# Conformer convolution block on eight cores: fewer split weight chunks, more taps on ScalarE, norm totals on VectorE

### Which function is being tuned?

```
hn = rmsnorm(x, norm_g)
a, b, gate = split(hn @ w_in, 3)            # w_in: 1024 x 6144
v = causal_dwconv(a * sigmoid(b), w_dw) + b_dw
v = silu(layernorm(v, ln_g, ln_b))          # mean and variance over the 2048 channels
x = x + (v * silu(gate)) @ w_out            # w_out: 2048 x 1024
out = rmsnorm(x, final_g)
```

### Which lines change?

- Full chunks are now G0 to G12 and the nine B blocks 0, 1, 2, 4, 6, 8, 10, 12, 14 (22 of 48); the seven other B, all A and the three late gates are split. Low parts of A blocks from 2 on come by DMA (14), those of A0, A1, seven B and G13 by VectorE, and those of G14, G15 and output chunks 0 and 1 by GpSimd, the first of them ahead of the power and three behind it.
- ScalarE multiplies 14 taps of each block, VectorE 17; GpSimd has 7 adds for each block instead of 6. Pair 0 is done block by block.
- `LOOK` is 6 (was 4), `RAW` 10 (was 6), `SPLIT` 5 (was 7), the budgets 3.7 (were 3.4).
- The shift comes from the first pair alone, and two pairs are centred afterwards.
- Sums over the first seven pairs and their squares are kept by VectorE (`add_total`, 28 instructions of 256 columns) in the two PSUM halves of `mean_bc` and `sq_bc`; TensorE then takes one matmul for each, and the last pair's four.
- In the head, 24 matmuls of ones run ahead of the sums of x, the last piece of x is folded by itself, and `h` is made ahead of the first low parts, of which three chunks instead of four are prepared in front.
- `y`'s low parts of blocks 0 to 8 lie where `h` was and the others where `h_lo` was; blocks 8 and 9 are groups of their own. `RSTD_AT` is (1, 4); the output projection waits for each bank's drain by itself; high and low parts of the output chunks have a new order (`OUT_AFTER_Y`).

```diff
-FULL_CHUNKS = (0, 1)
-FULL_GATES = tuple(range(6, 16))
-ACT_TAPS = 12
-DVE_TAPS = TAPS - ACT_TAPS
-ADDS = ACT_TAPS // 2
-ACT_STEP, DVE_STEP = 3.4, 3.4
-LOOK = 4
-RAW, SPLIT, PROD, PACC, SQ, UBANKS = 6, 7, 4, 6, 4, 4
-LO_BY_DMA = tuple(range(6, 3 * BLOCKS, 2))
+ACT_TAPS = (14,) * 8
+DVE_TAPS = tuple(TAPS - taps for taps in ACT_TAPS)
+ADDS = tuple(taps // 2 for taps in ACT_TAPS)
+ACT_STEP, DVE_STEP = 3.7, 3.7
+LOOK = 6
+HEAD_SPLITS = 3
+RAW, SPLIT, PROD, PACC, SQ, UBANKS = 10, 5, 4, 6, 4, 4
+LO_BY_DMA_FROM = 2
+SPLIT_B = (3, 5, 7, 9, 11, 13, 15)
 LATE = 3
-RSTD_AT = 1, 1
-OUT_FIRST = 3
-SHIFT_PAIRS = 2
-CENTER_PAIRS = 3
+RSTD_AT = 1, 4
+POOL_LO = 2
+SHIFT_PAIRS = 1
+CENTER_PAIRS = 2
 MERGE_AT = 8
-Y_GROUPS = [(0, 1), (1, 2)] + [(c, c + 2) for c in range(2, BLOCKS, 2)]
+TOTAL_PAIRS = 7
+TOTALS_AT = (12, 16, 20)
+SQUARES_AT = (1, 3, 5)
+Y_GROUPS = [(0, 1), (1, 2)] + [(c, c + 2) for c in range(2, 8, 2)] + [(8, 9), (9, 10)] + [(c, c + 2) for c in range(10, BLOCKS, 2)]
 LAST_K = 4
-Y_LO_1 = 10
-X_BC_K = 3
+Y_LO_1 = 9
+WARM = 9, 5, 5, 4, 1
+X_BC_K = 4
...
+def is_full(i):
+    if i >= N_IN:
+        return False
+    if i >= N_IN - LATE:
+        return False
+    kind, blk = ORDER[i]
+    return kind == PART_G or kind == PART_B and blk not in SPLIT_B
...
+def lo_by_pool(i):
+    return N_IN - LATE < i < N_IN + POOL_LO
...
+OUT_AFTER_Y = [(2,), (3,), (4, 5), (6, 7), (8, 9), (10,), (11,), (12, 13), (14, 15), ()]
...
+            products(ACT_UNTIL[N_IN - LATE - 1], 2 * len(COUPLES))
+            for i in range(N_IN - LATE, N_IN):
+                make_hi(i)
             drain(N_IN - LATE - 1)
-            products(ACT_UNTIL[N_IN - LATE - 1], 2 * ACT_TAPS * PAIRS)
             for p in range(PAIRS):
                 if SQUARE_STEP[p] >= N_IN - LATE:
                     square(p)
-            make_hi(N_IN + 1)
-            act.wait_ge(square_used, PAIRS)
+            for k in range(POOL_LO):
+                make_hi(N_IN + k)
+            act.wait_ge(sums_done, 1)
...
+            def add_total(total, all_of, piece, c, done):
+
+                if c == 0:
+                    nc.vector.tensor_scalar(total, piece, 1.0, None, op0=ALU.mult).then_inc(done, 1)
+                    return
+                dve.wait_ge(done, c)
+                nc.vector.tensor_tensor(total if c < 2 * TOTAL_PAIRS - 1 else all_of[:, :], total, piece, ALU.add)\
+                  .then_inc(done, 1)
...
-            for i in range(LOOK):
+            dve.wait_ge(x_bc, 1)
+            for n in range(X_PIECES):
+                dve.wait_ge(x_gained, KX * (n + 1))
+                to, piece = (part(t, n, KX * T).rearrange("p (k t) -> p k t", t=T) for t in (h, xg))
+                nc.vector.tensor_tensor(to, piece, bc_ps[:, 0:T].unsqueeze(1).broadcast_to([P, KX, T]), ALU.mult)\
+                  .then_inc(h_set, 1)
+            for i in range(HEAD_SPLITS):
                 make_lo(i)
...
-            add_products(adds_ready(ACT_UNTIL[N_IN - 1]), 2 * ADDS * PAIRS)
+            add_products(adds_ready(ACT_UNTIL[N_IN - 1]), len(ADD_ORDER))
...
+            make_lo(N_IN - LATE + 1)
             pool.wait_ge(v_eps_set, 1)
             nc.gpsimd.tensor_tensor(v_r, v_eps, half4[:, 0:TILES], ALU.pow).then_inc(v_rstd, 1)
+            for i in range(N_IN - LATE + 2, N_IN + POOL_LO):
+                make_lo(i)
...
+            def warm_up():
+
+                for n in range(X_PIECES + 1):
+                    if n:
+                        pe.wait_ge(x_in[n - 1], 16)
+                    for _ in range(WARM[n]):
+                        nc.tensor.matmul(u[UBANKS - 1][:, 0:P], ones_e[:, :], ones_e[:, :], start=True, stop=True)
...
+            def add_totals():
+
+                pe.wait_ge(total_c_set, 2 * TOTAL_PAIRS)
+                pe.wait_ge(total_s_set, 2 * TOTAL_PAIRS)
+                nc.tensor.matmul(mean_bc, ones_e[:, :], all_c[:, :], start=True, stop=False, skip_group_check=True)
+                nc.tensor.matmul(sq_bc, ones_e[:, :], all_s[:, :], start=False, stop=False, skip_group_check=True)
...
-            for i in range(N_IN - UBANKS, N_IN):
-                wait_drained(pe, i)
             for k in range(BLOCKS - LAST_K):
                 wait_lo(pe, N_IN + k)
                 wait_y(k)
                 for t in range(TILES):
                     for b in range(2):
+                        if k == 0:
+                            wait_drained(pe, N_IN - UBANKS + 2 * t + b)
                         last = out_step(k, t, b, False)
```

More of the change, by code:

```diff
@@ L88, in lo_on_dve, with lo_engine @@
 def lo_on_dve(i):
-    return i not in LO_BY_DMA
+    if i > N_IN - LATE:
+        return i >= N_IN + POOL_LO
+    return ORDER[i][0] != PART_A or ORDER[i][1] < LO_BY_DMA_FROM
+def lo_by_pool(i):
+    return N_IN - LATE < i < N_IN + POOL_LO
+def lo_engine(i):
+    return "pool" if lo_by_pool(i) else "dve" if lo_on_dve(i) else "dma"
 def nth_lo(i):
-    return sum(lo_on_dve(j) == lo_on_dve(i) for j in SPLIT_CHUNKS if j < i)
+    return sum(lo_engine(j) == lo_engine(i) for j in SPLIT_CHUNKS if j < i)
@@ L97, in lo_slot_use @@
 def lo_slot_use(i):
     n = nth_split(i)
-    return sum(not lo_on_dve(j) and (nth_split(j) - n) % SPLIT == 0 for j in SPLIT_CHUNKS if j < i) + 1
+    return sum(lo_engine(j) == "dma" and (nth_split(j) - n) % SPLIT == 0 for j in SPLIT_CHUNKS if j < i) + 1
 LAST_SPLIT_IN = max(i for i in SPLIT_CHUNKS if i < N_IN)
-def out_after_y(g):
-    return [k for k in (2 * g, 2 * g + 1) if OUT_FIRST <= k < BLOCKS]
-TAP, MERGE, CENTER = "tap", "merge", "center"
+OUT_AFTER_Y = [(2,), (3,), (4, 5), (6, 7), (8, 9), (10,), (11,), (12, 13), (14, 15), ()]
@@ new lines, with totals_at @@
+TAP, MERGE, CENTER, TOTAL_C, TOTAL_S = "tap", "merge", "center", "total_c", "total_s"
+def totals_at(p, n):
+    steps = []
+    if p == CENTER_PAIRS + 1 and n in TOTALS_AT:
+        steps.append((TOTAL_C, TOTALS_AT.index(n)))
+    if p > CENTER_PAIRS + 1 and p - 1 < TOTAL_PAIRS and n == TOTALS_AT[0]:
+        steps.append((TOTAL_C, p - 1))
+    if p == CENTER_PAIRS + 2 and n in SQUARES_AT:
+        steps.append((TOTAL_S, SQUARES_AT.index(n)))
+    if p > CENTER_PAIRS + 2 and p - 2 < TOTAL_PAIRS and n == SQUARES_AT[0]:
+        steps.append((TOTAL_S, p - 2))
+    return [(what, q, 0, side) for what, q in steps for side in range(2)]
@@ L114, in conv_order @@
+ADD_AT = {add: n for n, add in enumerate(ADD_ORDER)}
+FILLS = [(p, j, s) for p, j, s in COUPLES if j]
+FILL_AT = {couple: n for n, couple in enumerate(FILLS)}
 def conv_order():
@@ L119, in conv_order @@
     for p in range(PAIRS):
-        for n in range(2 * DVE_TAPS):
+        for n in range(2 * DVE_TAPS[p]):
             order.append((TAP, p, n // 2, n % 2))
+            order += totals_at(p, n)
             if p and n == MERGE_AT:
@@ L125, in conv_order @@
                 order.append((CENTER, (n - MERGE_AT) // 3 - 1, 0, 0))
-    return order + [(MERGE, PAIRS - 1, 0, side) for side in range(2)]
+    return order + [(TOTAL_S, q, 0, side) for q in range(PAIRS - 2, TOTAL_PAIRS) for side in range(2)]
 CONV = conv_order()
+LAST_MERGES = [(MERGE, PAIRS - 1, 0, side) for side in range(2)]
+TAPS_AND_MERGES = len(CONV)
+CONV += LAST_MERGES
 CONV_AT = {step: n for n, step in enumerate(CONV)}
@@ L188 @@
 SQUARE_STEP = [max(step_of(centered_at(p)) + 1, step_of(centered_at(0)) + 1 + p) for p in range(PAIRS)]
-SUM_STEP = [step + 1 for step in SQUARE_STEP]
-assert all(FULL[N_IN - LATE:N_IN]) and all(N_IN + k in SPLIT_CHUNKS for k in range(BLOCKS))
+LAST_FULL = max(i for i in range(N_IN) if FULL[i])
+assert LAST_FULL < N_IN - LATE and all(N_IN + k in SPLIT_CHUNKS for k in range(BLOCKS))
 assert SHIFT_STEP + 2 <= step_of(CONV_AT[TAP, CENTER_PAIRS, 0, 0]) < N_IN
@@ L479, in _ @@
                 nc.scalar.activation(part(h_hi, n, KX * T), part(h, n, KX * T), ACT.Copy).then_inc(h_hi_set, 1)
+            for i in range(HEAD_SPLITS, LOOK):
+                make_hi(i)
             act.wait_ge(wdw_in, 16)
@@ L613, in _ @@
                   .then_inc(x_added, 1)
-            dve.wait_ge(x_added, X_PIECES - 1)
-            nc.vector.tensor_tensor(x_sum[:, :], x_sq[:, 0:T], x_sq[:, T:2 * T], ALU.add).then_inc(x_added, 1)
+            dve.wait_ge(x_added, X_PIECES - 2)
+            for n, piece in enumerate((0, X_PIECES - 1)):
+                dve.wait_ge(x_squared, piece + 1)
+                at = piece * KX * T
+                nc.vector.tensor_tensor(part(x_sum, n, T), x_sq[:, at:at + T], x_sq[:, at + T:at + 2 * T], ALU.add)\
+                  .then_inc(x_folded, 1)
             dve.wait_ge(x_col, 1)
@@ L774, in _ @@
             pe.wait_ge(const_set, 4)
-            pe.wait_ge(x_added, X_PIECES)
-            for n in range(X_COLS):
-                last = nc.tensor.matmul(col_ps[0:XC, n:n + 1], x_sum[:, n * XC:(n + 1) * XC], ones[:, 0:1],
-                                        start=True, stop=True)
+            def warm_up():
[4 more added lines that the diff above has]
```

(8 more changed lines are left out.)

172 lines of the change are left out of this document (96 added, 76 removed).

### Where does the old version spend its time?

One profiled execution on the slowest core, in us unless ns is written; L12 is line 12 of the kernel. 1 busy time (PEld: TensorE's weight loads), 2 busy tenths in 40 slices (PEclk: granted clock), 3 DMA queues, 4 the chain that ended last, 5 costly groups with the idle time before them and its releaser, 6 DMA issues.

```text
span 281.5 us, 3981 instructions; the slowest of 8 cores (270.1 to 281.5 us)
## 1 busy us (share of the span) xinstructions
PE 239.8 (85%) x1336; PEld 216.8 (77%) x1336; DVE 228.2 (81%) x449; ACT 188.0 (67%) x349; POOL 137.5 (49%) x128
## 2 busy tenths in 40 slices
PE   0379949999989699999998989995169899999991
PEld 0367949999989599989998978883058788888880
DVE  0459374899999999999999999999977399984043
ACT  3137874799999969899999969841036468662121
POOL 2400213398998987977999999980001000000000
PEclk9999986999999799999999999886658888888887
DMA  6972999659978989688407912422002299900011
GB/s 150 291 244 64 281 285 295 194 134 240 278 169 232 249 241 232 158 223 190 110 2 181 343 55 88 123 110 75 0 3 75 75 316 331 365 35 0 0 75 75
DMA packets 13556, 46.34 MB, mean 165 GB/s; under 512 B 1632, under 2 KB 1888, under 8 KB 13536
## 3 DMA queue, kind: packets, MB, share of 16 engines
q1 hardware_dynamic: 11232, 37.71, 40.5%
q0 software_dynamic: 2304, 8.39, 16.6%
HBM read 45.04 MB, written 1.05 MB: 164 GB/s over the span
## 4 chain that ended last, share of the span: by engine, by line
DVE 53%; PE 25%; DMA 8%; issue 6%; ACT 5%; SPq 2%; DVEq 0%; POOLq 0%; POOL 0%; ACTq 0%
DVE acc L599 35%; PE u L873 16%; DVE w_lo L549 10%; PE u L816 5%; DMA w_raw<-w_in_dram 4%; DMA w_lo<-w_in_dram 4%; PE u L824 3%; ACT w_hi L416 2%; DVE conv L570 2%; DVE v L558 2%; DVE acc L596 1%; DVE h L632 1%; PE bc_ps L842 1%; ACT w_lo L419 1%; DVE conv L576 1%
## 5 line engine op out<-in xcount | busy, mean ns | idle before, releaser
L599 DVE SCALAR_TENSOR_TENSOR acc<-v,wdw,acc 128x256 f32<-128x256 f32 x288 | 115.6, 476 | 0.0
L754 POOL TENSOR_TENSOR pacc<-pacc,prod 128x512 f32<-128x512 f32 x80 | 108.3, 1429 | 10.1 <-ACT prod L463 9.8
L824 PE MATMUL u<-h_hi,w_hi 128*128 128x286 f32 (+1 forms) x288 | 87.1, 303 | 5.4 <-DMA w_lo<-w_in_dram 5.4
L824 PE MATMUL u<-h_lo,w_hi 128*128 128x286 f32 (+1 forms) x288 | 85.4, 297 | 0.0
L824 PE MATMUL u<-h_hi,w_lo 128*128 128x286 f32 (+1 forms) x288 | 85.2, 296 | 0.0
L463 ACT ACTIVATE prod<-v,wdw 128x256 f32<-128x256 f32 x160 | 69.3, 509 | 4.9 <-POOL pacc L754 4.6
L549 DVE TENSOR_TENSOR w_lo<-w_raw,w_hi 128x1024 fp32r<-128x1024 f32 x36 | 59.1, 1653 | 14.9 <-ACT w_hi L416 14.9
L416 ACT ACTIVATE w_hi<-w_raw 128x1024 fp32r<-128x1024 f32 x52 | 54.5, 1056 | 10.1 <-DMA w_raw<-w_in_dram 8.5
L824 PEld LDWEIGHTS u<-h_hi,w_hi 128*128 128x128 f32 x288 | 55.5, 193 | 6.3 <-issue 6.0
L824 PEld LDWEIGHTS u<-h_lo,w_hi 128*128 128x128 f32 x288 | 55.5, 193 | 0.2
L824 PEld LDWEIGHTS u<-h_hi,w_lo 128*128 128x128 f32 x288 | 55.4, 192 | 0.0
(11 more groups left out here) (68 smaller groups left out, 212.8 us busy)
## 6 DMA issues: line engine op xcount, KB each, us to landing
w_raw<-w_in_dram SPq DMA_DIRECT2D x48, 512.0 KB, 7.2
w_lo<-w_in_dram POOLq DMA_DIRECT2D x16, 512.0 KB, 7.4
w_raw<-w_out_dram SPq DMA_DIRECT2D x16, 512.0 KB, 6.7
x_sb<-xT_dram SPq DMA_DIRECT2D x4, 288.0 KB, 5.2
rows<-x_rows_dram SPq DMA_DIRECT2D x2, 512.0 KB, 8.8
out_dram<-rows SPq DMA_DIRECT2D x4, 256.0 KB, 2.0
fin_g<-final_g_dram SPq DMA_DIRECT2D x1, 512.0 KB, 7.5
wdw<-w_dw_dram SPq DMA_DIRECT2D x1, 248.0 KB, 9.5
```

Of the source, the lines that this page charges most:

```text
L599: nc.vector.scalar_tensor_tensor(out=a, in0=tap(c, k), scalar=weight(c, k), in1=a, op0=ALU.mult, op1=ALU.add)\
L754: nc.gpsimd.tensor_tensor(total, total, part(prod, fill % PROD, 2 * TOK), ALU.add)\
L824: last = nc.tensor.matmul(to, stationary(w, i, k), hk(hp, k, lo), start=k == 0 and n == 0, stop=k == KD - 1 and n == 2)
```

### How long did it take before?

| | us |
|---|---|
| median of 3 runs | 282.08 (281.94 to 282.24) |
| the profiled execution | 283.27 |
| its span, slowest core (core 0) | 281.5 |
| spans of all cores | 270.1 to 281.5 |
| VectorE busy | 228.2 (81%) |
| TensorE matmul busy | 239.8 (85%) |
| ScalarE busy | 188.0 (67%) |
| GpSimd busy | 137.5 (49%) |

### Faster or slower?

The kernel now needs 8.7% less time.

The changed kernel takes 257.35 us (median of 6 runs, 255.85 to 258.99) against 281.98 us (281.67 to 282.24) for the kernel before on the same chip: ratio 0.913, 95% interval 0.908 to 0.917. Forecast were 256.0, in a range of 247 to 268. The number came out by luck, through two errors that cancel: the convolution loop ends 6 us later than forecast, and the output projection runs 5 us faster.

A forecast was written before the change was run, and what follows sets the result against it. VectorE was taken to bound the loop: first tap 31 plus its stream 150.4 gave 181.4, taken as 182; plus turn 15.2 and rest 57.0, span 254.2; plus 1.8, 256.0 us, range 247 to 268.

The forecast's parts named there:

- T: End of the last merge in the convolution loop: 206.3 us before, forecast 182.
- turn: From the last merge to the first output matmul: 18.2 us before, forecast 15.2.
- the rest: From the first output matmul to the end, output projection and tail: forecast unchanged at 57.0 us.
- VectorE's stream: VectorE's work from first tap to last merge, taken as the bound: 168.0 us before, forecast 150.4.
- GpSimd's adds ending last: Sign of a wrong forecast at the loop's end; the last add was expected 3 to 8 us before the last merge.
- rival (a): Convolution loop: full chunks bring TensorE's clock to 0.81 and make it the bound; last merge 186, 260 us; chance 0.17.
- rival (d): The change brings more: output projection at clock 1.00, -7 us, or low parts unheld, -8; 247 us; chance 0.12.
- the term of the low parts: Seven low parts on VectorE in the loop at 2.3 us each: 16.3 us, bounds 8 and 26.
- The totals: 28 new VectorE instructions in the loop at 0.40 us each: 11.2 us, bounds 9 and 20.
- The head: Stretch up to the first tap: 38.3 us before, forecast 31, bounds 29 and 36.
- Rival (b): Convolution loop: GpSimd becomes the bound at 20.0 us a pair; last merge 190 to 191, 265 us; chance 0.15.
- Rival (c): Convolution loop: GpSimd's adds run disturbed all the time, 24.5 us a pair; slower than before, 295 us; chance 0.04.

The follow-up runs named there:

- e3: Changed kernel without the high-weight by low-activation product in the split chunks ahead of the late gates (23 x 8 matmuls fewer): 252.09 us.
- e2: Changed kernel with B1, B2, B4 to B14 split again, only B0 full: 279.54 us, ratio 0.989 to the kernel before.
- e8: Changed kernel with output chunks 0 and 1's low parts on VectorE and B10, B12, B14 also split: 279.89 us.
- b5: Kernel before with 14 taps on ScalarE, the changed kernel's full B blocks and gates, lookahead 6, ten raw and five split buffers: 286.42 us, ratio 1.010.
- e1: Changed kernel without its 24 warm-up matmuls in the head: 259.12 us, ratio 0.917 to the kernel before.
- e6: Changed kernel with the low parts of output chunks 0 and 1 made by VectorE instead of GpSimd: 256.47 us, ratio 0.902 to the kernel before.
- b2: Kernel before with nine B blocks and all gates full (25 of 48 chunks), nothing else changed: 278.55 us, ratio 1.012.
- b1: Kernel before with 14 of 31 taps on ScalarE and GpSimd instead of 12, nothing else changed: 280.77 us, ratio 1.017.
- b3: Kernel before with both 14 taps on ScalarE and GpSimd and the 25 full chunks: 280.39 us, ratio 1.016.
- e7: Changed kernel with the lookahead, raw buffers and split slots of before (4, 6 and 7): 266.15 us, ratio 0.966 to the kernel before.

### Why was the prediction right in the number?

Forecast and measured, by the prediction's own parts:

| part | forecast | measured |
|---|---|---|
| first tap | 31 | 34.6 |
| first tap to T | 151 | 153.5 |
| turn, T to first output matmul | 15.2 | 14.0 |
| the rest | 57.0 | 52.0 |
| span | 254.2 | 254.1 |

**The failed step is the one that kept VectorE the bound.** T = 182 was the sum of VectorE's stream, and measured is 188.1, with VectorE idle for 17.0 us of the loop; the prediction itself had named over 10 us as a sign that it is wrong, and GpSimd's adds ending last as another (below). What happened is rival (a), to which it had given 0.17: TensorE at 0.81. Its set of five was put at 19.4 us and measured 19.45, its T at 186. The same chunk costs show in the rows of core 2 of before; the mistake was to rest on core 0, the slowest then, which had 1.00 in the loop. Every core has 0.81 there now, core 0 too (window 60 to 150 us: 0.81), where the prediction wanted 1.00 for core 0. e3 settles it: less work for TensorE alone moved T by 7 us.

**The payback.** Rival (a) named it as an argument against itself: cores that had 0.81 in the loop ran the output projection at 1.00 before. In after that is 0.96 over the stretch, 52.0 us instead of 57.0. The prediction put it into rival (d) only; T + 6.1, turn - 1.2 and rest - 5.0 cancel, and that they do is luck. The other half of (d), low parts without a hold, came too, but took no 8 us off T, since VectorE was no longer the bound.

**VectorE's terms.** Measured from the first tap to T are 136.5 us busy and 17.0 idle, forecast 146.4 and 4. Most of the difference is the term of the low parts, 16.3 us for seven: in that stretch they took 7.4 us, six of 1.22 each and the start of one more (B3's stands ahead of the first tap, at 26.59), as none was held. The prediction took the mean of before, 2.3 each, within its bounds of 1.13 and 3.7; e2 and e8 show that either end could have come, depending on whether the high part is ready in GpSimd's pause. The totals were sized well (28 in 12.0 us at 0.43, forecast 11.2). But that the sum matmuls taken off TensorE give nothing is true only while VectorE is the bound: by b5's rows they are 14.7 us.

**The head** was mis-sized by 3.6 us: bounds 29 to 36 held. h did come ahead, but from 20 us on TensorE ran at 0.81: B1 full 4.69 us (forecast 3.8), A1 3.52 (3.1), and the product v waited 5.41 us for B1's sigmoid. That sigmoid began only at 33.69, 1.0 us after A1 had ended (32.70), behind seven of ScalarE's products. The warm-up was put at 1.0 us and measured 1.3 at the first tap (e1, mean over the cores, on another chip).

**GpSimd** kept TensorE's pace; its last fold ended at 187.64 and the merges waited 1.37 and 0.25 us for it, where the prediction had it done 3 to 8 us ahead. Rival (b) did not come: after the first pairs a pair takes what TensorE gives, and the undisturbed last one 16.2 us (171.42 to 187.64; 18.0 forecast, 16.3 without its two DMA issues and the held port). The next bound behind TensorE is there (e3: 181). Rival (c) did not come either. Its shape is what e2 and e8 show, with the hold on VectorE's side.

**The turn** came 1.2 us short of the forecast. The sums of the last pair ran at full rate (0.86 us for four records in the chain, against half rate before, 2.08); three low parts of GpSimd took 7.27 us (2.4 each, 2.5 estimated) and held y's first block, as foreseen, for 2.3 us in all. e6 takes that away and measures 1.0.

**The hold and the level of the clock.** A low part waits until GpSimd is through with a whole batch of instructions: 8.44 us in e2, 7.25 in e8, 22.11 in b2. The Trainium skill (SBUF — State Buffer, section SBUF: two separate sides) says that a VectorE operation with two SBUF inputs and a GpSimd operation exclude each other for a whole instruction. The traces agree in kind, but the wait is longer than one instruction, and the measured time counts. In after all cores had 0.81 in the loop. The Trainium skill (TensorE: Matmul & The Clock Gate, section Seeing it yourself) speaks of a step to 13/16 for a whole die: after agrees in level and in that cores 0 and 2 fell alike (0.81). In a run of the changed kernel on the third chip, cores 0 and 1 had a mean clock of 0.92 and cores 2 and 3 of 0.87, so the measurement differs there.

### What carries over to other kernels?

Before you sum the engine that is the bound, sum the next one at the worst clock that any core of the trace shows, not at that of the slowest core: here the bound moved to TensorE as soon as it had no idle time. An operation that another engine can hold has no price of its own; ask when its input is ready against the other's batches, for three more of them moved T by 19 us on one core here (by 3 on another), while those that met a pause cost 1.22 each. And once the bound has moved, count again what the edits take off the new one: the sums priced at nothing were 14.7 us of TensorE's time.

### What was not expected of the hardware?

The level of 0.81 was the same everywhere; what moved is its place. In before, cores 2 and 3 had it from about 54 to 213 us and then 1.00, while core 0 had 1.00 until about 175 and 0.81 to the end. In after all cores had it from about 20 to 182 us, and then 1.00, though TensorE did not pause there. Windows of core 2 of after:

```profile
20.00:30.00 10.00, 10.00 (x51) 8.66 (x50) 4.91 (x7) 7.15 (x10) 1.05 (x1) 0.81 1.01 323
...
178.00:183.00 5.00, 5.00 (x22) 4.26 (x21) 5.00 (x14) 4.34 (x11) 5.00 (x5) 0.85 0.34 105
184.00:190.00 6.00, 6.00 (x29) 5.28 (x29) 3.50 (x7) 3.80 (x6) 5.32 (x5) 1.00 0.48 166
```

After paid in the loop and had its output projection at 1.00 (192 matmuls in 52 us); in e2, after pauses of TensorE at 130 to 140 us, 0.81 came back near 200 us and the projection ran at it. On the second chip the mean clock between the first tap and T was 0.92 to 0.94 for b1, b2, b3 and e7, with 12, 25, 25 and 22 full chunks; the changed kernel itself did not run there. What decides the place stays open: no run here varies it alone.
